# Stick-breaking attention and SwiGLU trunk on 8 cores: the two first key products fed by half tiles, an explicit order of splits, GpSimd left with constants

### Which function is being tuned?

```python
# D_MODEL 1024, SEQ 512, DEPTH 2, 16 heads of 64, D_FF 2816, all float32
def stick_breaking_attention(h, w_qkv, q_gain, k_gain, w_o):
    q, k = rmsnorm(q, q_gain), rmsnorm(k, k_gain)      # per head
    z = q.k / sqrt(64); mask = key_pos < q_pos
    log_1m = where(mask, log_sigmoid(-z), 0)
    tail = reverse_cumsum(log_1m) - log_1m
    a = where(mask, exp(log_sigmoid(z) + tail), 0)
    return (a @ v) @ w_o
for i in range(2):
    h = rmsnorm(x, mix_norm[i])
    x = x + (stick_breaking_attention(h, ...) if i == 0 else multiscale_pool_mixer(h, ...))
    h = rmsnorm(x, ffn_norm[i])
    x = x + swiglu_ffn(h, ffn_w_gu[i], ffn_w_down[i])
```

### What was edited?

- **Start.** XT comes in eight DMAs of 256 KB, items 0 and 1 in two halves each, interleaved. ACT and DVE split tile by tile and half by half in that order. PE's first stage (start) multiplies keys 0 and 1 together; key 1 runs two tiles behind key 0.
- **Order of items.** k0, k1, v(0,0), v(0,1), four q, one q, k2, v(1,0), three q, v(1,1), k3 and so on. The query items lie between value and key items.
- **Splits.** Each stage ("split",) is one split of the next item. Parts that went together have stages of their own (klo, vout, qout, qnorm). 34 items are split within PLAN.
- **Queries** have PSUM banks of their own (QUERIES, banks 3 and 7).
- **Squares.** ACT squares all eight tiles in two instructions of 128 x 2048; DVE adds them in three (2048, 1024, 512 columns). GpSimd has memsets and affine selects only. XSQ lies in the last four RAW buffers, so load(12) waits for all_stats.
- **Own rows** (XOT to HT) come after the squares; the mask's cast on DVE comes before all stages of PLAN.
- WHOLE, HTW and FTW, which were empty or unused, go. w_used is waited for by the order of use (USED). The rest of the program, the FFNs and the pooling layer, is as before.

```diff
+    ("start",), ("split",), ("v", 0, 0), ("squares",), ("kout", 0), ("xq",), ("split",), ("split",), ("stats",), ("split",),
+    ("v", 0, 1), ("v", 0, 2), ("split",), ("split",), ("kout", 1), ("sums", 0), ("split",), ("split",), ("split",),
+    ("q", 0, 0), ("v", 0, 3), ("q", 0, 1), ("vout", 0, 0), ("q", 0, 2), ("qout", 0), ("knorm", 0), ("klo", 0), ("sums", 1),
+    ("q", 0, 3), ("q", 1, 0), ("knorm", 1), ("k", 2, 0), ("vout", 0, 1), ("v", 1, 0), ("klo", 1), ("k", 2, 1), ("split",),
+    ("split",), ("split",), ("v", 1, 1), ("qnorm", 0), ("q", 1, 1), ("q", 1, 2), ("kout", 2), ("q", 1, 3), ("split",),
+    ("split",), ("qout", 1), ("qnorm", 1), ("sums", 2), ("v", 1, 2), ("knorm", 2), ("vout", 1, 0), ("turn_q",), ("k", 3, 0),
+    ("split",), ("soft", 0), ("split",), ("v", 1, 3), ("scores", 0), ("scores", 1), ("klo", 2), ("k", 3, 1), ("vout", 1, 1),
...
+    ("kout", 6), ("split",), ("av", 3), ("k", 6, 1), ("vout", 2, 1), ("tails", 4), ("k", 7, 0), ("sums", 6), ("knorm", 6),
+    ("klo", 6), ("k", 7, 1), ("v", 3, 0), ("kout", 7), ("tails", 5), ("scores", 6), ("sums", 7), ("knorm", 7), ("av", 4),
+    ("av", 5), ("split",), ("v", 3, 1), ("klo", 7), ("split",), ("wo", 0, 0), ("split",), ("split",), ("soft", 6),
+    ("wo", 0, 1), ("scores", 7), ("v", 3, 2), ("vout", 3, 0), ("soft", 7), ("v", 3, 3), ("tails", 6), ("wo", 0, 2),
+    ("vout", 3, 1), ("tails", 7), ("split",), ("wo", 1, 0), ("split",), ("av", 6), ("av", 7), ("wo", 1, 1), ("split",),
+    ("split",), ("wo", 1, 2), ("wo", 0, 3), ("wo", 1, 3),
...
 def proj(*use):
-            return bank((4, 5, 2)[BANK_OF[use]])
+            return bank((2, 4, 5)[BANK_OF[use]])
+        QUERIES = [bank(3), bank(7)]
...
+                if i == SQUARES_FROM:
+                    sp.wait_ge(all_stats, 1)
...
+            load_x(0)
+            load_half(0, 0)
+            load_x(1)
+            load_x(2)
+            load_half(1, 0)
+            load_x(3)
+            load_half(0, 1)
...
+            load_x(7)
             load(2)
             load(3)
+            sp.dma_start(XOT[:], xq_t_in).then_inc(xq_t_loaded, 16)
+            load(4)
+            load(5)
             sp.dma_start(XQ[:], xq_in).then_inc(xq_loaded, 16)
             sp.dma_start(MASKF[:], mask_in).then_inc(mask_loaded, 16)
...
-                nc.gpsimd.tensor_tensor(XSQ[:, k, :], XT[:, k, :], XT[:, k, :], ALU.mult).then_inc(pool_sq, 1)
...
+            def token_squares():
+                act.wait_ge(eps_ready, 1)
+                for n in range(2):
+                    nc.scalar.activation(XSQ[:, 4 * n:4 * n + 4, :], XT[:, 4 * n:4 * n + 4, :], ACT.Square).then_inc(x_squared, 1)
...
+            def own_rows():
+                dve.wait_ge(xq_t_loaded, 16)
+                nc.vector.tensor_tensor(XOT[:], XOT[:], VEC[:, 0:KT].unsqueeze(2).broadcast_to([P, KT, OWN]), ALU.mult)\
+                    .then_inc(xo_scaled, 1)
+                dve.wait_ge(xo_hi, 1)
+                nc.vector.tensor_tensor(HT[:, :, OWN:TWO], XOT[:], HT[:, :, 0:OWN].bitcast(F32), ALU.subtract).then_inc(xo_lo, 1)
+
             dve.wait_ge(const_ready, 6)
             nc.vector.tensor_scalar(NEGBELOW[:], TRIF[:], -1.0, -1.0, ALU.mult, ALU.add).then_inc(rounded, 1)
             dve.wait_ge(mask_loaded, 16)
             nc.vector.tensor_copy(MASKB[:], MASKF[:].unsqueeze(2).broadcast_to([P, QB, 2])).then_inc(mask_ready, 1)
...
+            def token_squares():
+                for n, tiles in enumerate((4, 2, 1)):
...
+                    nc.vector.tensor_tensor(XSQ[:, 0:tiles, :], XSQ[:, 0:tiles, :], XSQ[:, tiles:2 * tiles, :], ALU.add)\
+                        .then_inc(x_summed, 1)
...
+            def first_keys():
+
+                for step in range(KT + 2):
+                    for a in range(2):
+                        k = step - 2 * a
+                        if 0 <= k < KT:
+                            if k == 0:
+                                pe.wait_ge(half_lo, a + 1)
+                            elif k == KT // 2:
+                                pe.wait_ge(w_lo, a + 1)
+                            if a == 0:
+                                pe.wait_ge(hl_done, k + 1)
+                            key_tile(a, k, WH[W_SLOT[a]], WL[RAW_SLOT[a]])
```

More of the change, by code:

```diff
@@ L55 @@
 PLAN = [
[L56 to L70, removed]
@@ L81, in number_items @@
     for stage, *at in PLAN:
-        if stage == "k" and at[1] == 0:
+        if stage == "start":
+            names += [("k", 0), ("k", 1)]
+        elif stage == "k" and at[1] == 0:
             names.append(("k", at[0]))
         elif stage == "q":
-            names += [("q", at[0], i) for i in range(4)]
+            names.append(("q", *at))
         elif stage == "v" and at[1] % 2 == 0:
@@ L99, with count_used @@
 PLACE = {name: i for i, name in enumerate(ITEMS)}
+def count_used():
+    used = []
+    for stage, *at in PLAN:
+        if stage == "start":
+            used += [("k", 0), ("k", 1)]
+        elif stage == "k" and at[1] == 1:
+            used.append(("k", at[0]))
+        elif stage == "v" and at[1] % 2 == 1:
+            used.append(("v", at[0], at[1] // 2))
+        elif stage in ("q", "wo"):
+            used.append((stage, *at))
+    used += [name for name in ITEMS if name not in used]
+    return {name: n + 1 for n, name in enumerate(used)}
+USED = count_used()
+USED_AT = [USED[name] for name in ITEMS]
 PROJ_BANKS = 3
@@ L104 @@
 for _stage, *_at in PLAN:
-    if _stage == "k" and _at[1] == 0 or _stage == "q":
-        _uses.append((_stage, _at[0]))
+    if _stage == "start":
+        _uses += [("k", 0), ("k", 1)]
+    elif _stage == "k" and _at[1] == 0:
+        _uses.append(("k", _at[0]))
     elif _stage == "v" and _at[1] == 0:
@@ L578, in _ @@
             for stage, *at in PLAN:
-                if stage == "k" and at[1] == 0:
-                    refill("k", at[0])
+                if stage == "split":
+                    hi(split[0])
+                elif stage == "xq":
+                    own_rows_hi()
+                elif stage == "squares":
+                    token_squares()
+                elif stage == "stats":
+                    token_stats()
                 elif stage == "kout":
@@ L736, in _, with lo_half, normed_lo @@
                 .then_inc(gqk_ready, 1)
-            for k in range(KT):
+            def lo_half(i, half):
+                cols = slice(half * HALF, (half + 1) * HALF)
+                dve.wait_ge(w_hi if half else half_hi, i + 1)
+                nc.vector.tensor_tensor(WL[RAW_SLOT[i]][:, cols], RAW[RAW_SLOT[i]][:, cols], WH[W_SLOT[i]][:, cols].bitcast(F32),
+                                        ALU.subtract).then_inc(w_lo if half else half_lo, 1)
+                split[0] = i + 1
+            def normed_lo(k):
                 dve.wait_ge(hh_done, k + 1)
@@ L867, in _ @@
             for stage, *at in PLAN:
-                if stage == "k" and at[1] == 0:
-                    refill("k", at[0])
+                if stage == "split":
+                    lo(split[0])
+                elif stage == "xq":
+                    own_rows()
+                elif stage == "squares":
+                    token_squares()
+                elif stage == "stats":
+                    token_stats()
                 elif stage == "kout":
@@ L1145, in output @@
                 return mm
-            E
             for stage, *at in PLAN:
-                if stage == "stats":
+                if stage == "start":
+                    first_keys()
+                elif stage == "stats":
                     all_token_stats()
@@ L1156, in _ @@
                 elif stage == "q":
-                    queries(at[0])
+                    queries(*at)
                 elif stage == "turn_q":
```

324 lines of the change are left out of this document (135 added, 189 removed), and 3 rows, old and new, of the table PLAN.

### What does the profiler show before the change?

The page is one execution under the profiler, slowest core; times in us unless marked ns, Lnnn a source line. Parts: engine busy times, 40 slices in busy tenths (PEclk is TensorE's granted clock), DMA queues, the critical chain, the costliest instruction groups (busy, mean ns, idle before and its releaser), DMA issues.

```text
span 398.2 us, 5007 instructions; the slowest of 8 cores (393.8 to 398.2 us)
## 1 busy us (share of the span) xinstructions
PE 345.6 (87%) x1761; PEld 261.0 (66%) x1761; DVE 299.9 (75%) x395; ACT 271.9 (68%) x408; POOL 17.5 (4%) x28
## 2 busy tenths in 40 slices
PE   0689599999899899897699999999935978998995
PEld 0356389889889799874466666666634756666653
DVE  0999667736764564386769999998849689999994
ACT  1947757565647445475667788796636799999990
POOL 2930000000000000010000000000000000000000
PEclk9999879999999899898699999999976799999999
DMA  7999962122221111269999999999999999999900
GB/s 166 331 345 293 361 237 65 53 54 60 68 86 53 55 53 55 53 190 307 334 348 310 342 318 355 345 321 311 342 349 323 313 330 352 344 331 308 356 21 13
DMA packets 25768, 92.11 MB, mean 231 GB/s; under 512 B 3168, under 2 KB 3248, under 8 KB 25744
## 3 DMA queue, kind: packets, MB, share of 16 engines
q1 hardware_dynamic: 25744, 91.79, 71.3%
HBM read 91.52 MB, written 0.26 MB: 230 GB/s over the span
## 4 chain that ended last, share of the span: by engine, by line
PE 54%; DVE 29%; ACT 8%; issue 6%; DMA 2%; SPq 0%; ACTq 0%; DVEq 0%
DVE WL L722 17%; PE PS L1009 16%; PE PS L1010 15%; PE PS L1011 15%; ACT WH L447 3%; DVE HL L739 2%; DMA XT<-in_x_t 2%; PE PS L1204 2%; PE PS L1205 2%; DVE F L914 1%; PE PS L1116 1%; DVE KN L797 1%; DVE RK L791 1%; PE PS L1118 1%; ACT RK L514 1%
## 5 line engine op out<-in xcount | busy, mean ns | idle before, releaser
L722 DVE TENSOR_TENSOR WL<-RAW,WH 128x1024 fp32r<-128x1024 f32 x166 | 195.8, 1222 | 26.8 <-ACT WH L447 26.6
L447 ACT ACTIVATE WH<-RAW 128x1024 fp32r<-128x1024 f32 x166 | 166.2, 1052 | 3.7 <-PE PS L1011 3.1
L1009 PE MATMUL PS<-HH,WH 128*128 128x512 f32 x64 | 29.0, 454 | 18.5 <-DVE WL L722 17.7
L1009 PE MATMUL PS<-WH,HT 128*80 128x512 f32 x104 | 42.0, 404 | 0.0
L1010 PE MATMUL PS<-WL,HT 128*80 128x512 f32 x104 | 41.6, 400 | 0.0
L1011 PE MATMUL PS<-WH,HT 128*80 128x512 f32 x104 | 41.5, 399 | 0.0
L1009 PE MATMUL PS<-WH,HH 128*128 128x256 f32 x128 | 38.3, 299 | 0.0
L1010 PE MATMUL PS<-WL,HH 128*128 128x256 f32 x128 | 37.3, 291 | 0.0
L1011 PE MATMUL PS<-WH,HL 128*128 128x256 f32 x128 | 37.3, 291 | 0.0
L1204 PE MATMUL PS<-WH,HT 128*128 128x512 f32 x88 | 36.9, 420 | 0.0
L1205 PE MATMUL PS<-WL,HT 128*128 128x512 f32 x88 | 35.8, 406 | 0.0
(11 more groups left out here) (173 smaller groups left out, 611.2 us busy)
## 6 DMA issues: line engine op xcount, KB each, us to landing
RAW<-in_weights SPq DMA_DIRECT2D x166, 512.0 KB, 18.2
XT<-in_x_t SPq DMA_DIRECT2D x4, 512.0 KB, 9.7
XOT<-in_x_q_t SPq DMA_DIRECT2D x1, 320.0 KB, 11.3
XQ<-in_x_q SPq DMA_DIRECT2D x1, 320.0 KB, 14.0
X<-in_x_own SPq DMA_DIRECT2D x1, 320.0 KB, 18.6
GAIN<-in_rows SPq DMA_DIRECT2D x1, 320.0 KB, 6.6
GAIN_MIX<-in_rows SPq DMA_DIRECT2D x1, 320.0 KB, 15.8
SCALE<-in_rows SPq DMA_DIRECT2D x1, 320.0 KB, 16.8
```

What stands on the lines that cost most here:

```text
L447: nc.scalar.activation(WH[W_SLOT[i]][:], RAW[RAW_SLOT[i]][:], ACT.Copy).then_inc(w_hi, 1)
L722: nc.vector.tensor_tensor(WL[RAW_SLOT[i]][:], RAW[RAW_SLOT[i]][:], WH[W_SLOT[i]][:].bitcast(F32), ALU.subtract).then_inc(w_lo, 1)
L1009: nc.tensor.matmul(out_, lh, rh, start=start, stop=False, skip_group_check=check)
```

### What were the times without the change?

| | us |
|---|---|
| median of 3 runs | 400.33 (398.92 to 409.64) |
| the profiled execution, its own time | 399.94 |
| its span, slowest core (core 1) | 398.2 |
| spans of the eight cores | 393.8 to 398.2 |
| PE, DVE, ACT busy | 345.6, 299.9, 271.9 |
| HBM read | 91.52 MB |

### What was predicted before the run?

Attention was taken to be bound by PE and its waits, the change lying wholly there. Gains of 8.1 to 65 us, 9.7 to attention's end and 3.5 in the tail, 21.3 off 399.94, gave 379; range 371 to 391.

### Faster or slower?

Change in run time: -5.3%.

| | before | after |
|---|---|---|
| median | 404.99 (4 runs, 398.92 to 409.90) | 390.34 (4 runs, 378.42 to 404.80) |
| ratio | | 0.947 (0.940 to 0.954) |
| the profiled execution, its own time | 399.94 | 378.42 |
| its span, slowest core | 398.2 (core 1) | 376.7 (core 3) |
| PE, DVE, ACT busy | 345.6, 299.9, 271.9 | 337.1, 294.4, 272.1 |

The account below looks back on a forecast made before the run.

Parts of the forecast that it names:

- What bounds the kernel: Attention, to 187.6 us, is set by PE and its waits; 26.5 us are lost behind the first matmul, 13.5 ahead.
- The start: First keys: PE starts at 7.7 us instead of 13.5, and both keys are done at 23 instead of 32.5.
- The mask: After the keys: mask lands at 24.9 us, DVE's queued split waits, PE idles 3.3 us, a half-clock stretch costs 1.5.
- To 65 us: From the keys to the queries' end at 65.0 us: PE gains a lead of 8.1 us.
- DVE sets the pace: From 26.3 us to the queries' end, DVE's chain of sums, own rows and splits determines when PE proceeds.
- the lead: PE work done by 65 us, 48.0 against 38.4 before: 9.6, less 1.5 for half clock, gives 8.1 us.
- The middle: From 65 us to attention's end: waits of 2.0, 1.4 and 1.2 and three half-clock stretches go, 9.7 us.
- The tail: Attention's end: later splits move from ahead of X to behind it, 3.5 us gained, or nothing.
- The old waits: Rival, chance 0.20: in attention the new order has waits as large; only start and tail gain, giving 389.
- The stream: Rival, chance 0.10: weight loads become the limit, seen as ACT idle on RAW in the second FFN; 385.
- More than forecast: Rival, chance 0.06: mask early and no half-clock stretch, 5 us more gained, 372 or less.
- PE never at full clock: Rival, chance 0.04: pauses in the start, 7.7 to 65 us, keep PE at half rate; up to 419.

Follow-up runs that it names:

- e5: Kernel before with three stages of PLAN moved: scores 6 and 7 one value part later, av 7 two wo items earlier; 391.5 and 392.3 us, ratio 0.978.
- e4: Changed kernel with the splits of items 34 to 37 put back ahead of X at attention's end; 384.3 us, ratio 0.959.
- e9: e1 with key 1 after key 0, x and items 0 and 1 in 512 KB pieces, GpSimd squaring x tiles 0 to 3; 374.2 us, ratio 0.935.
- e1: Changed kernel with DVE's mask wait and cast moved from ahead of all stages to the end of the token statistics; 375.2 us, ratio 0.937.
- e10: Changed kernel, mask wait kept, with 512 KB pieces and key 1 after key 0; 378.8 us, ratio 0.946.
- e12: Kernel before without GpSimd's arithmetic: ACT squares all eight tiles, DVE adds them; spans 394.3 to 398.0 us on cores 2 to 7 (before, 393.8 to 397.8).
- e8: e1 with kout 6 and a split moved behind k61, and DVE's XOT scaling ahead of its sums of squares; 374.8, 374.8 and 376.1 us, ratio 0.939.
- e2: Changed kernel, mask wait kept, with GpSimd squaring x tiles 0 to 3 again; 379.5 us, ratio 0.947.
- e3: e1 with PE doing all eight tiles of key 0, then all of key 1; 375.8 us, ratio 0.940.
- e11: e3 with ACT's first squares (x tiles 0 to 3) moved ahead of HH of tile 6; 377.0 us, ratio 0.941.
- e6: e1 with x and items 0 and 1 loaded in 512 KB pieces; spans 368.9 to 370.4 us on cores 4 to 7 (e1, 368.3 to 371.8).

### Why was the prediction right, and where not?

The sum, 21.3, met 21.5 of span. Its terms did not fall where it put them, and one of its mechanisms is not what the trace shows.

- **What bounds the kernel: right.** Attention is PE and its waits, and what e5 and e4 move in it shows in the whole time.
- **The start: the times right, in part by luck.** PE's first matmul came at 9.4 (7.7; the other cores 7.1 to 8.7), the keys' end at 22.84 (23). The late start was made up by the clock: 10 of the 48 matmuls at half rate, where four or five tiles, 12 to 15 matmuls, were charged, and no pause, where the terms as written, from 7.7 on, give 21.5 and not 23. That with two keys PE and not the feed is late did hold: the last HL ends at 18.7, and PE has no gap until 22.84. But by the prediction's own figures keys that end anywhere before 26.3 are early enough, and so it came out: half pieces, keys in turn and GpSimd's four multiplications can all be brought back without loss (e9, within 1 us of e1), and the first two with the mask wait kept (e10). Slow HL, which the prediction counts among the losses of the old start, is no lever either: without GpSimd's arithmetic it takes 0.74 us there, and the kernel before is no faster (e12). GpSimd's additions, beside which HL took 1.34 us in the mean, were not put back into the changed kernel.
- **The mask: right in kind, too small.** It landed at 26.8 (24.9; 25.3 to 28.0 over the cores), the hole was 5.4 (3.3), the half-clock stretch 6.8 us at 5.98 busy, 3 us or more of cost (1.5). e1 gives the price of the whole term, 3.3 us, and not the 8 or so of its parts, since the sums are late next.
- **To 65 us: "DVE sets the pace" is the step that missed.** From 30 to 65 us PE is busy for 35.00 of 35, on every core, and DVE for 26.64 (core 3); e8 shortens DVE's chain and gains nothing. DVE's chain was timed well (the own rows' sums at 38.0), but it holds PE up only at the mask. The time came out near for another reason: what is left of the 48.0 us behind the two keys, 36.8, put behind 26.3 with the 1.5 for the clock, gives 64.6, as the chain on DVE gave 65.0. The queries were done at 67.6, for the two mask terms, and the lead was 6.9 (8.1).
- **What carries this lead** is among the parts left in e9. No hole and no half clock follow the queries, since value items of 5.7 us of PE stand between queries of 1.4. This is argued from the traces; a kernel before with that order alone was not run. Nor was the order of the loads taken back, by which PE starts some 2 us earlier in e9 than in the kernel before.
- **The middle: right.** 9.7 predicted; 11.2 between the two traces, 8.7 by e5, whose edit undoes just the waits that were named, and whose trace lacks their half-clock stretches too.
- **The tail: a term missing.** 3.5 predicted, for the splits ahead of X; e4 measures 5.8 (4.8 against e2). The pause also costs a half-clock stretch of 6.8 us, which stands in the kernel before as well and was not charged. Some of that comes back later in the FFN, where DVE, ACT and the stream are near full: the two spans differ by 21.5, the first FFN matmuls by 22.1.
- **Rivals.** The old waits did not come back (0.5 us lost in 105). The stream came closer than forecast but did not decide: ACT's waits for loads from 170 us on are the row below, and e1 and e9 still gained. "More than forecast" needed the mask early, and e1 shows that this alone is not enough for 372.

```profile
ACT WH L465 <- DMA RAW<-in_weights: 0.2, 1, 0.2
```

- **PE never at full clock: no.** The matmuls were at full rate 4.4 us after the first one, and the clock was full again at 34.2, 6.0 us after PE's restart. The prediction's reading of the Trainium skill (TensorE: Matmul & The Clock Gate, Part 1, What's actually happening), by which the keys would go at half rate to 28.2, with 381 at the end, is not what the trace shows; that idle time brings the half rate back, as the page says, it does show, at 27.4 within the 5.4 us hole. What the rival feared, a start with pauses that stays at half rate, is seen in e3 and e11, where key 1 follows key 0: until 19.3 us on core 1 of e3, until 24.4 on core 3 of e11.

By cause: 8.7 for the pairs' order (e5), 5.8 for X ahead of the splits (e4), and the rest of the 21.1, 6.6, for what was changed up to 68 us, close to the lead of 6.9 read there. The rest is a difference of runs on several chips and takes the parts to add up, so it is known to a microsecond or two.

### What carries over to other kernels?

In a queue that is served in order, a wait for something small and not yet wanted (a mask, wanted at the first scores) belongs where its data is long there; here the move was worth 3.3 us, for two lines. Before work is spent on feeding a stage earlier, look at what the stage behind it waits for: half tiles, paired keys and a faster HL all showed in the trace, and none in the time. To learn which engine sets the pace of a stage, look for gaps on the one that is said to wait: a chain that is timed rightly can still hold nobody up. Keep splits out of the way of the operation that ends a layer (e4). Long items among short ones that cost DVE nearly as much as PE are what the traces suggest for the hole behind the queries, and no run tests that alone.

### What did the runs show of the hardware?

- Stretches at clock 0.50 were 3.4, 6.8, 10.2 and 20.5 us long in the traces (the last in the pooling layer, on four cores of the kernel before). In dense work most begin behind a pause of PE: in the kernel before behind waits of 1.2 to 2.0 us, and taking three such waits, 4.6 us in all, away gave 8.7 us (e5). But the same waits were followed by one stretch on cores 3 and 4, by three on core 1, and core 6 of the changed kernel has the stretch of the row below, with no pause over 0.5 us in the 95 us before it. What brings it stays open.

```profile
124.60:128.00 3.40, 3.40 (x9) 2.63 (x9) 2.70 (x8) 0.31 (x1) 0.00 (x0) 0.50 0.00 0
```

- Cores of one program differ by it: in e11 four fall back to it among the first keys, two stay at it for 16 us from their first matmul, two do neither, and the spans differ by 6 us.
- GpSimd slows DVE by how much it does beside: in the mean HL took 0.75 us alone, 0.87 with GpSimd's four multiplications (e2), 1.34 with its additions as well (in the kernel before; 1.52 in the median), and 0.74 in the kernel before without them (e12).
- The mask's small load, behind items 4 and 5 in the queue, landed only at 26.8 us, 15.0 after its issue, with the DMA engines full (340 GB/s from 22 to 30). In e6 it was issued at 8.4 to 10.3 us on cores 4 to 7, in e1 at 12.7 to 14.3, and landed at 25.5 to 26.0 and 25.8 to 27.4: its place in the queue, not its size or the time of its issue, fits that.
